# Two of down's four chunks as rounded products, and a new order at merge's start

## The chip, the cores and the metric

The kernel runs on one core of a Trainium2 chip. The metric is the device time of one execution in microseconds (us).

## The reference

Two transformer-like blocks over 1024 tokens of width 1024, in float32. The first has attention and two convolution branches in two layers. The second has three sequence branches (state space, stick-breaking attention, gated delta net), which are merged with gates, and behind them a mixture of 32 experts. What the change touches is the merge and the experts:

```python
branch_proj = jnp.einsum("bsie,ied->bsid", branches, w_branch[l])
gates = jax.nn.sigmoid(br_gate).reshape(bsz, s, N_BRANCH, d)      # br_gate: columns of h @ w_in
merged = jnp.sum(gates * branch_proj, axis=2)
...
def expert_block(args):                                           # xi: 128 tokens x 1024
    xi, e = args
    return (jax.nn.silu(xi @ w_gate[e]) * (xi @ w_up[e])) @ w_down[e]
yb = lax.map(expert_block, (xb, block_expert))
```

Each token goes to two experts. Tokens are sorted by expert and padded to blocks of 128. w_gate and w_up are 1024 x 512 for an expert, w_down is 512 x 1024.

## The kernel before, in words

All large products but down's are done as **three products of rounded parts**: each float32 operand is split into a rounded part (`_hi`, type fp32r, made by ScalarE or GpSimd) and the rest (`operand - hi`, made by VectorE or GpSimd). `split_matmul` (lines 434 to 436) then issues rest x hi, hi x rest and hi x hi into the same PSUM bank. Down runs as plain FP32 products (line 3507).

**experts** (from line 3366). 32 fixed blocks, one for each expert, are unrolled (`FIXED`); blocks that are needed beyond these run in pairs in a loop on the engines. In this execution it makes one turn, so 34 blocks run. Every engine has its own program, and only semaphores tie them together.

- SP loads for each block w_gate, w_up and w_down, 2 MB each (line 3415), into two buffers of each (`wg`, `wu`, and `wd`, which lies in `h_t`). The rows go round the partitions, `(k p) n -> p k n`: partition p gets rows p, 128 + p and so on. It waits on `used` (a count of the pieces that TensorE has finished) or on `d_made`.
- GpSimd gathers the block's 128 rows of tokens into `xb`.
- TensorE goes, for block b: `gate_up(b)`, `turn_a(b - 1)` (four transposes of the activations, line 3497), `turn_x(b + 1)` (eight transposes of the next tokens, line 3474), `down(b - 1)`. Down thus lies one block behind.
- gate and up are eight **pieces** of two 128-row chunks each: 0 to 3 gate, 4 to 7 up. ScalarE rounds a piece into one of four slots of `expert_hi` (`RING`, line 3540), VectorE makes its rest in place (line 3605). A slot is free when the piece four places before has been used.
- ScalarE's order in a step: round pieces 4 to 7, silu (`gate`), round the next block's pieces 0 to 2, `keep_a` (the transposed activations out of PSUM, line 3558), `round_x`, round the next piece 3.
- VectorE's order: rests of pieces 4 to 7 and of the next 0 to 2, `multiply` (line 3620), `rest_x`, the rest of the next piece 3, `keep_rows` (down's result out of PSUM, line 3627).

After the fixed blocks ScalarE does, in a row, store(30), keep_a(31) and store(31), and likewise at the end of the loop's turn.

**merge** (from line 2918) multiplies for each of three branches the gate columns of w_in with h, and w_branch with the branch y, on TensorE: eight gate chunks and then four branch chunks for each half of the tokens. The first gate weights come in four quarters; ScalarE rounds each (`round_first`, line 420), VectorE makes its rest (`rest_first`, line 426). The branch y is rounded in eight pieces into free columns of x_r and h_r (line 3020); the rests are made in place (line 3039). The first branch product waits for all eight. GpSimd splits all other weights (lines 2977 and 2980).

Of the kernel before, what the change touches and what calls it, by code (L numbers as in the profile page):

```python
# [7 lines left out]
ALU = mybir.AluOpType  # L8
# [2904 lines left out]
def merge(nc, k, a, dst):  # L2913
# [5 lines left out]
    with ExitStack() as es, stage(nc, names) as s, nc.Block() as block:  # L2919
# [91 lines left out]
        @block.scalar  # L3011
        def _(act):
            for i in range(NB):
                if i:
                    act.wait_ge(s.products, 8 + 32 * i)
                else:
                    for q in range(QUARTERS):
                        round_first(nc, act, s, hi[:, 0, 0:DK, :], w[:, 0, 0:DK, :], q)
                for n in range(2 * BK):
                    nc.scalar.activation(y_hi(n), y_half(k.y, i, n), ACT.Copy).then_inc(s.y_rounded, 1)  # L3020
                def turn(m):
                    for u in range(2):
                        for b in range(2):
                            q = 2 * u + b
                            act.wait_ge(s.products, m * 8 + (32 * i + 8 + 2 * q + 1))
                            act.wait_ge(s.multiplied, m * 4 + (16 * i + q + 3))
                            nc.scalar.activation(sg[b][:, :], gp[q][:, :], ACT.Sigmoid).then_inc(s.sigmoided, 1)  # L3027
                turns(act, i, turn)

        @block.vector  # L3030
        def _(dve):
            dve.sem_inc(s.multiplied, 4)
            dve.sem_inc(s.summed, 1)
            for i in range(NB):
                for q in range(0 if i else QUARTERS):
                    rest_first(nc.vector, s, rest[:, 0, 0:DK, :], w[:, 0, 0:DK, :], hi[:, 0, 0:DK, :], q)
                for n in range(2 * BK):
                    dve.wait_ge(s.y_rounded, 2 * BK * i + n + 1)
# [319 lines left out]
def prefetch_experts(nc, k, a, r):  # L3358


    for u in range(2):
        for dst, src, sem in ((r.wg[u], a.w_gate_2, r.gate_in[u]), (r.wu[u], a.w_up_2, r.up_in[u])):
            nc.sync.dma_start(dst[:, :, :], src[0, u].rearrange("(k p) n -> p k n", p=P)).then_inc(sem, 16)


def experts(nc, k, a, r):
# [5 lines left out]
    FIXED, PIECES, RING = N_EXPERTS, 8, 4  # L3372

    def count(b, per, extra):

        turn, base = b
        return base * per + extra if turn is None else turn * (2 * per) + (base * per + extra)

# [3 lines left out]
    with ExitStack() as es:  # L3382
        def sb(n, shape, dt=F32):
# [4 lines left out]
                 "used silu_done mult_done a_made a_kept d_made d_kept stored0 stored1")  # L3388
        with stage(nc, names) as s, nc.Block() as block:
# [4 lines left out]
            wd = [flat_h[:, u * FK * D:(u + 1) * FK * D].rearrange("p (k n) -> p k n", n=D) for u in range(2)]  # L3394
            idx = r.idx
# [4 lines left out]
            sg, at = sb("sg", [P, FF]), sb("abt", [P, FK, P])  # L3400
            ab, yb = two("ab", [P, FF]), two("yb", [P, D])
# [6 lines left out]
            def weights(u, p, rest):  # L3408
                plain, view = (r.wg[u], r.wg_r[u]) if p < 4 else (r.wu[u], r.wu_r[u])
                return (view if rest else plain)[:, 2 * (p % 4):2 * (p % 4) + 2, :]  # L3410

            @block.sync
            def _(sp):
                def load(dst, src, e, sem):
                    sp.dma_start(dst, src[bass.ds(e, 1)].rearrange("o (k p) n -> p (o k) n", p=P)).then_inc(sem, 16)

                def load_up(b, u, e):
                    sp.wait_ge(s.used, count(b, 8, 4 - 2 * PIECES))
                    load(r.wg[u][:, :, :], w_gate, e, r.gate_in[u])
                    sp.wait_ge(s.used, count(b, 8, 8 - 2 * PIECES))  # L3420
                    load(r.wu[u][:, :, :], w_up, e, r.up_in[u])
# [44 lines left out]
            def _(pe):  # L3466
                def turn_x(b, u):
                    pe.wait_ge(gathered[u], count(b, 8, 16 - 8 * u))
                    for half in range(2):
                        if later(b):  # L3470
                            pe.wait_ge(s.x_rest, count(b, 2, half - 1))
                        for q in range(4):
                            c = 4 * half + q
                            m = nc.tensor.transpose(xp[half][:, q, :], xb[u][:, c * P:(c + 1) * P], k.ident)
                        m.then_inc(s.xt_made, 1)

                def gate_up(b, u):
                    pe.wait_ge(s.x_rest, count(b, 2, 2))
                    for p in range(PIECES):
# [4 lines left out]
                        pe.wait_ge(s.w_rest, count(b, PIECES, p + 1))  # L3484
                        for jj in range(2):
                            j = 2 * (p % 4) + jj
                            m = split_matmul(nc, (gp if p < 4 else up)[:, :], (x_hi[:, j, :], x_rest[:, j, :]),
                                             (w_hi[:, p % RING, jj, :], weights(u, p, True)[:, jj, :]),
# [3 lines left out]
                def turn_a(b, u):  # L3492
                    pe.wait_ge(s.mult_done, count(b, 1, 1))
                    if later(b):
                        pe.wait_ge(s.a_kept, count(b, 1, 0))
                    for q in range(FK):
                        m = nc.tensor.transpose(ap[:, q, :], ab[u][:, q * P:(q + 1) * P], k.ident)
                    m.then_inc(s.a_made, 1)

                def down(b, u):  # L3500
                    pe.wait_ge(s.a_kept, count(b, 1, 1))
                    pe.wait_ge(down_in[u], count(b, 8, 16 - 8 * u))
                    for half in range(2):
                        if later(b):
                            pe.wait_ge(s.d_kept, count(b, 2, half - 1))
                        for j in range(FK):
                            m = nc.tensor.matmul(dp[half][:, :], at[:, j, :], wd[u][:, j, half * 512:(half + 1) * 512],  # L3507
                                                 start=j == 0, stop=j == FK - 1)
# [23 lines left out]
            def _(act):  # L3532
                def round_weights(b, u, p):
                    if p == 0:
                        act.wait_ge(r.gate_in[u], count(b, 8, 16 - 8 * u))
                    if p == 4:
                        act.wait_ge(r.up_in[u], count(b, 8, 16 - 8 * u))
                    if p >= RING or later(b):
                        act.wait_ge(s.used, count(b, PIECES, p - RING + 1))
                    nc.scalar.activation(w_hi[:, p % RING, :, :], weights(u, p, False), ACT.Copy).then_inc(s.w_hi, 1)  # L3540
# [7 lines left out]
                def gate(b):  # L3548
                    act.wait_ge(s.used, count(b, PIECES, 4))
# [4 lines left out]
                def keep_a(b):  # L3554
# [3 lines left out]
                    nc.scalar.activation(at[:, :, :], ap[:, :, :], ACT.Copy).then_inc(s.a_kept, 1)  # L3558
# [11 lines left out]
                def step(this, before, after, next_weights, last, u):  # L3570
# [12 lines left out]
                    if next_weights:  # L3583
                        round_weights(after, 1 - u, 3)
# [4 lines left out]
                store((None, FIXED - 2), 0)  # L3589
                keep_a((None, FIXED - 1))  # L3590
                store((None, FIXED - 1), 1)
                with act.Fori(0, turns) as i:
# [4 lines left out]
                    store((i, FIXED), 0)  # L3597
                    keep_a((i, FIXED + 1))
# [3 lines left out]
            def _(dve):  # L3602
                def take_rest(b, u, p):
                    dve.wait_ge(s.w_hi, count(b, PIECES, p + 1))
                    nc.vector.tensor_tensor(weights(u, p, True), weights(u, p, False), w_hi[:, p % RING, :, :].bitcast(F32),  # L3605
                                            ALU.subtract).then_inc(s.w_rest, 1)

# [7 lines left out]
                def multiply(b, u):  # L3615
                    dve.wait_ge(s.silu_done, count(b, 1, 1))
                    dve.wait_ge(s.used, count(b, PIECES, 8))
# [28 lines left out]
                for b in range(FIXED):  # L3646
                    step((None, b), (None, b - 1) if b else None, (None, b + 1), b < FIXED - 1, b % 2)
                keep_rows((None, FIXED - 1), 1)
                with dve.Fori(0, turns) as i:
                    for p in range(4):  # L3650
                        take_rest((i, FIXED), 0, p)
                    for u in range(2):
                        step((i, FIXED + u), (i, FIXED) if u else None, (i, FIXED + u + 1), u == 0, u)
                    keep_rows((i, FIXED + 1), 1)
# [201 lines left out]
```

## Time and profile before

| | |
|---|---|
| median of 3 runs | 4471.29 us (4468.15 to 4476.75) |
| the profiled execution | 4473.15 us, its span 4471.3 us |
| mean granted clock of TensorE | 0.931 |
| TensorE busy | 3903.1 us, 87% |
| VectorE busy | 2278.8 us, 51% |
| ScalarE busy | 1472.3 us, 33% |
| DMA | 470.30 MB, mean 105 GB/s |

The profile is of one execution. A busy TensorE is not one at its peak, since a matmul's end is modelled and the next begins before it. So a product's cost is read from start to start. The granted clock is 1.00 at 2.4 GHz and 0.50 at 1.2 GHz. An idle time is told with what ended it.

### The profile page before, as it was taken

What the parts mean: (1) busy time and instruction counts of PE and PEld (TensorE: products, weight loads), DVE (VectorE), ACT (ScalarE), POOL (GpSimd) and SP (SyncE); (2) the same over time, 40 slices, a digit from 0 to 9 for tenths busy, and PEclk for the clock granted to TensorE, in tenths of its full rate; (3) what the DMA queues carried; (4) which work ended last, traced back from release to release, by engine and by line L of the source; (5) the groups of instructions that cost most, each with busy time, mean ns of one, the idle gap of its engine ahead of it and who ended that gap; (6) DMA issues with size and microseconds to landing.
All of it is one profiled execution on the core that took longest, in us unless ns stands there. A gap on an engine that the chain in (4) does not pass through costs nothing. (4 is left out here: it accounts for less than half of the span.)

```text
span 4471.3 us, 42204 instructions
## 1 busy us (share of the span) xinstructions
PE 3903.1 (87%) x16003; PEld 2776.6 (62%) x16003; DVE 2278.8 (51%) x2747; ACT 1472.3 (33%) x2447; POOL 862.4 (19%) x386
## 2 busy tenths in 40 slices
PE   5998799989698799997867889887999997999995
PEld 2886455567486355564635866574777765666663
DVE  6563566651392566632338426435022335666655
ACT  3112455530211445422141235414011124555541
POOL 0342200002252200011311011135343320000001
PEclk8999899989899799988988999998999998999997
DMA  5111122222111112122312112140333246999994
GB/s 226 34 38 26 26 85 85 85 97 94 45 47 31 26 57 62 62 80 71 43 15 66 48 39 20 19 38 15 43 43 42 52 146 258 381 381 382 382 345 171
DMA packets 331488, 470.30 MB, mean 105 GB/s; under 512 B 40125, under 2 KB 195106, under 8 KB 329762
## 3 DMA queue, kind: packets, MB, share of 16 engines
q1 hardware_dynamic: 319058, 423.17, 32.1%
q0 software_dynamic: 7344, 26.74, 1.6%
q10 hardware_dynamic: 4896, 17.83, 1.0%
q8 instruction: 122, 2.00, 0.2%
q14 instruction: 68, 0.56, 0.0%
HBM read 395.87 MB, written 71.83 MB: 105 GB/s over the span
## 5 line engine op out<-in xcount | busy, mean ns | idle before, releaser
L1217 PE MATMUL values<-probs,vp 128*128 128x512 f32 x672 | 349.9, 602 | 12.0 <-issue 6.4
L1303 ACT ACTIVATE probs<-scores 128x512 f32<-128x512 f32 (+1 forms) x336 | 196.0, 583 | 311.3 <-PE scores L436 309.6
L1520 POOL TENSOR_TENSOR out_hi<-out_w,ones 128x1024 fp32r<-128x1024 f32 x21 | 51.1, 2433 | 1124.2 <-DMA out_w<-in_w_out 1095.9
L434 PE MATMUL scores<-q_hi,k_rest 97*128 97x512 f32 (+1 forms) x336 | 263.6, 785 | 0.0
L776 DVE SCALAR_TENSOR_TENSOR conv_out<-conv_in,vectors,conv_out 128x1295 f32<-128x1295 f32 (+1 forms) x120 | 256.2, 2135 | 4.3
L3507 PE MATMUL dp<-h_t,abt 128*128 128x512 f32 x544 | 241.9, 597 | 3.1 <-ACT abt L3558 3.1
L3540 ACT ACTIVATE expert_hi<-wu 128x1024 fp32r<-128x1024 f32 x136 | 144.6, 1063 | 243.8 <-PE gp L436 243.8
L434 PE MATMUL gates_ps<-x_t_r,gates_w_r 128*128 128x512 f32 (+1 forms) x560 | 210.4, 376 | 11.2 <-POOL gates_w_r L426 11.2
L1384 DVE TENSOR_REDUCE mx<-made 128x1 f32<-128x640 f32 (+1 forms) x272 | 203.8, 794 | 28.7 <-PE made L1153 28.1
L435 PE MATMUL gates_ps<-h_t_r,gates_hi 128*128 128x512 f32 (+1 forms) x560 | 209.9, 375 | 0.0
L436 PE MATMUL gates_ps<-x_t_r,gates_hi 128*128 128x512 f32 (+1 forms) x560 | 209.7, 374 | 0.0
L3605 DVE TENSOR_TENSOR wu_r<-wu,expert_hi 128x1024 fp32r<-128x1024 f32 x136 | 166.7, 1226 | 77.0 <-ACT expert_hi L3540 68.9
L434 PE MATMUL out_ps<-h_t_r,out_w_r 128*128 128x512 f32 (+1 forms) x448 | 172.7, 385 | 20.2 <-DVE out_w_r L426 16.0
L3605 DVE TENSOR_TENSOR wg_r<-wg,expert_hi 128x1024 fp32r<-128x1024 f32 x136 | 165.9, 1225 | 21.4 <-ACT expert_hi L3540 10.1
L434 PE MATMUL merge_g<-x_t_r,merge_w_r 128*128 128x512 f32 x384 | 156.9, 408 | 21.8 <-POOL merge_w_r L2980 13.4
L3507 PEld LDWEIGHTS dp<-h_t,abt 128*128 128x128 f32 x544 | 100.6, 190 | 119.2 <-issue 114.0
L436 PE MATMUL out_ps<-h_t_r,out_hi 128*128 128x512 f32 (+1 forms) x448 | 170.8, 381 | 0.0
L1153 PE MATMUL made<-k_hi,q_hi 96*128 96x512 f32 (+2 forms) x528 | 128.4, 360 | 34.6 <-ACT k_hi L1266 17.2
L1217 PEld LDWEIGHTS values<-probs,vp 128*128 128x128 f32 x672 | 111.4, 190 | 74.9 <-issue 42.7
L3027 ACT ACTIVATE merge_sg<-merge_g 128x512 f32<-128x512 f32 x48 | 28.7, 599 | 388.5 <-PE merge_g L436 388.5
L435 PE MATMUL merge_g<-h_t_r,merge_hi 128*128 128x512 f32 x384 | 155.6, 405 | 0.0
L436 PE MATMUL merge_g<-x_t_r,merge_hi 128*128 128x512 f32 x384 | 155.4, 405 | 0.0
(604 smaller groups left out, 9686.5 us busy)
## 6 DMA issues: line engine op xcount, KB each, us to landing
wg<-in_w_gate SPq DMA_DIRECT2D x34, 2048.0 KB, 10.3
wu<-in_w_up SPq DMA_DIRECT2D x34, 2048.0 KB, 11.9
h_t<-in_w_down SPq DMA_DIRECT2D x34, 2048.0 KB, 10.2
slot_rows<-zero_rows SPq DMA_DIRECT2D x16, 1536.0 KB, 9.9
ahead_w<-in_w_ada SPq DMA_DIRECT2D x48, 512.0 KB, 3.9
slot_rows<-yb ACTq DMA_DIRECT2D x34, 512.0 KB, 8.3
gates_w<-in_w_in SPq DMA_DIRECT2D x26, 512.0 KB, 4.0
open_w<-in_w_mod SPq DMA_DIRECT2D x8, 1536.0 KB, 17.1
```

The source lines that it names most:

```text
L434: nc.tensor.matmul(out, lhs[1], rhs[0], start=start, stop=False, **kw)
L435: nc.tensor.matmul(out, lhs[0], rhs[1], start=False, stop=False, **kw)
L436: return nc.tensor.matmul(out, lhs[0], rhs[0], start=False, stop=stop, **kw)
L776: step(nc.vector.scalar_tensor_tensor(o, i, wt, o, ALU.mult, ALU.add))
L1153: x = nc.tensor.matmul(out[:, c:c + w], q_hi[g % 2][0:QK, j * P:(j + 1) * P], k_hi[g % 2][0:QK, keys], start=True, stop=True)
L1217: nc.tensor.matmul(O[b % 2][:, 0:w], vp[g // 2 % 2][:, kb, g % 2 * VD:g % 2 * VD + P], pr[m % 3][:, 0:w], start=kb == 0, stop=kb == nk - 1 ...
L1303: nc.scalar.activation(pr[m % 3][:, 0:w], S[m % 2][:, 0:w], ACT.Exp, scale=scale).then_inc(s.exped, 1)
L1384: nc.vector.tensor_reduce(mx[:, p, j:j + 1], src, AX.X, ALU.max).then_inc(s.maxed, 1)
L1520: nc.gpsimd.tensor_tensor(hi[:, c, :, :], wt[:, c, :, :], all_ones(k), ALU.mult).then_inc(s.split, 1)
L3507: m = nc.tensor.matmul(dp[half][:, :], at[:, j, :], wd[u][:, j, half * 512:(half + 1) * 512], start=j == 0, stop=j == FK - 1)
L3540: nc.scalar.activation(w_hi[:, p % RING, :, :], weights(u, p, False), ACT.Copy).then_inc(s.w_hi, 1)
L3605: nc.vector.tensor_tensor(weights(u, p, True), weights(u, p, False), w_hi[:, p % RING, :, :].bitcast(F32), ALU.subtract).then_inc(s.w_rest, 1)
```

## The change

- **Down.** Chunks 0 and 1 of w_down (pieces 8 and 9 of a block, 128x1024 each) are rounded and multiplied as three products; chunks 2 and 3 stay FP32 products. Their pieces go through the same ring of four, between piece 7 of the next block and pieces 0 of the block after that. `piece(b, p)` numbers all pieces in that order, and all counts on `used`, `w_hi` and `w_rest` go by it.
- **The activations.** keep_a writes two halves, `at_hi` (rounded) and `at`; VectorE makes `at_rest` (`rest_a`). Down waits for both.
- **Orders.** ScalarE: ..., gate, round down's two pieces, the next pieces 0 and 1, keep_a, round_x, the next pieces 2 and 3. VectorE: rests of 4 to 7, of down's two, of the next 0 and 1, multiply, rest_a, rest_x, rests of the next 2 and 3, keep_rows.
- **Layout.** All three expert weights are loaded as `(p k) n -> p k n`: partition p gets k rows that lie together, 16 KB. To match, turn_x and turn_a transpose every eighth or fourth column (`each_nth`).
- **merge.** For the first branch the first four pieces of y are rounded ahead of the first quarter of weights, and the other four between the quarters, on ScalarE and VectorE alike.

```diff
             for i in range(NB):
-                else:
-                    for q in range(QUARTERS):
-                        round_first(nc, act, s, hi[:, 0, 0:DK, :], w[:, 0, 0:DK, :], q)
                 for n in range(2 * BK):
+                    if i == 0 and n >= BK:
+                        round_first(nc, act, s, hi[:, 0, 0:DK, :], w[:, 0, 0:DK, :], n - BK)
                     nc.scalar.activation(y_hi(n), y_half(k.y, i, n), ACT.Copy).then_inc(s.y_rounded, 1)
...
+    def each_nth(x, n, i):
+        return x[:, :].rearrange("p (m n) -> p n m", n=n)[:, i, :]
+    def piece(b, p):
+        turn, base = b
+        if turn is not None:
+            return turn * (2 * STEP) + (FIXED * STEP + PIECES * (base - FIXED) + p if p < PIECES else
+                                        FIXED * STEP + 2 * PIECES + SPLIT * (base - FIXED) + p - PIECES)
+        if p < PIECES:
+            return max(STEP * base - SPLIT, 0) + p
+        return STEP * base + STEP + p - (SPLIT if base < FIXED - 1 else STEP)
...
-                    sp.dma_start(dst, src[bass.ds(e, 1)].rearrange("o (k p) n -> p (o k) n", p=P)).then_inc(sem, 16)
+                    sp.dma_start(dst, src[bass.ds(e, 1)].rearrange("o (p k) n -> p (o k) n", p=P)).then_inc(sem, 16)
...
                 def down(b, u):
+                    pe.wait_ge(s.a_kept, count(b, 2, 2))
+                    pe.wait_ge(s.a_rest, count(b, 1, 1))
                     pe.wait_ge(down_in[u], count(b, 8, 16 - 8 * u))
+                    if later(b):
+                        pe.wait_ge(s.d_kept, count(b, 2, 0))
+                    for j in range(SPLIT):
+                        pe.wait_ge(s.w_rest, piece(b, PIECES + j) + 1)
+                        for half in range(2):
+                            m = split_matmul(nc, dp[half][:, :], (at_hi[:, j, :], at_rest[:, j, :]),
+                                             (w_hi[:, ring(b, PIECES + j), half, :], weights(u, PIECES + j, True)[:, half, :]),
+                                             start=j == 0, stop=False)
+                        m.then_inc(s.used, 1)
                     for half in range(2):
-                        for j in range(FK):
+                        for j in range(SPLIT, FK):
...
                 def round_weights(b, u, p):
                     if p >= RING or later(b):
-                        act.wait_ge(s.used, count(b, PIECES, p - RING + 1))
+                        act.wait_ge(s.used, piece(b, p) - RING + 1)
...
                     gate(this)
+                    if before:
+                        round_down(before, 1 - u)
                     if next_weights:
-                        for p in range(3):
+                        for p in range(2):
                             round_weights(after, 1 - u, p)
                     if before:
                         keep_a(before)
                     round_x(after)
                     if next_weights:
-                        round_weights(after, 1 - u, 3)
+                        for p in range(2, 4):
+                            round_weights(after, 1 - u, p)
...
+                def rest_a(b):
+                    dve.wait_ge(s.a_kept, count(b, 2, 2))
+                    nc.vector.tensor_tensor(at_rest[:, :, :], ap[:, 0:SPLIT, :], at_hi[:, :, :].bitcast(F32), ALU.subtract)\
+                        .then_inc(s.a_rest, 1)
...
                     for p in range(4, 8):
                         take_rest(this, u, p)
+                    if before:
+                        rest_down(before, 1 - u)
                     if next_weights:
-                        for p in range(3):
+                        for p in range(2):
                             take_rest(after, 1 - u, p)
                     multiply(this, u)
+                    if before:
+                        rest_a(before)
                     rest_x(after)
                     if next_weights:
-                        take_rest(after, 1 - u, 3)
+                        for p in range(2, 4):
+                            take_rest(after, 1 - u, p)
...
                 store((None, FIXED - 2), 0)
+                round_down((None, FIXED - 1), 1)
                 keep_a((None, FIXED - 1))
```

## Rows read from the trace of the kernel before

**Rows 1.** The page's slices, TensorE: busy tenths, 40 slices of the span.

```profile
PE   5998799989698799997867889887999997999995
```

**Rows 2.** Table by stretch: us; busy us and count by engine; PEclk, DMA share, GB/s.

```profile
4000.43:4019.72 19.29, 19.29 (x78) 13.35 (x77) 13.08 (x13) 10.32 (x12) 0.94 (x1) 1.00 1.03 382
```

**Rows 3.** Timeline of one expert: start us, us, engine, line, operation, [idle before <-releaser].

```profile
4000.02 0.80 PE L434 MATMUL gp<-expert_hi,x_rest 128*128 128x512 f32 x1
...
4005.95 0.39 PE L434 MATMUL up<-expert_hi,x_rest 128*128 128x512 f32 x1
...
4010.27 1.06 ACT L3540 ACTIVATE expert_hi<-wg 128x1024 fp32r<-128x1024 f32 x1 [0.31 <-PE up L436]
...
4011.22 0.40 PE L436 MATMUL up<-expert_hi,x_hi 128*128 128x512 f32 x1
...
4011.65 0.37 SPq L3415 DMA_DIRECT2D wu<-in_w_up  x1
...
4011.89 1.04 PE L3474 MATMUL xp<-mats,xb 128*128 128x128 f32 x8
...
4012.77 7.11 PE L3507 MATMUL dp<-h_t,abt 128*128 128x512 f32 x16
...
4013.28 0.19 PEld L3507 LDWEIGHTS dp<-h_t,abt 128*128 128x128 f32 x1 [0.24 <-issue]
...
4018.86 0.19 PEld L3507 LDWEIGHTS dp<-h_t,abt 128*128 128x128 f32 x1 [0.24 <-issue]
...
4019.32 0.80 PE L434 MATMUL gp<-expert_hi,x_rest 128*128 128x512 f32 x1
```

**Rows 4.** Groups, 4000 to 4300 us: xcount | busy us, mean ns | idle before.

```profile
L3540 ACT ACTIVATE expert_hi<-wg 128x1024 fp32r<-128x1024 f32 x63 | 66.9, 1062 | 8.9 <-PE up L436 8.9
...
L3605 DVE TENSOR_TENSOR wg_r<-wg,expert_hi 128x1024 fp32r<-128x1024 f32 x62 | 76.0, 1226 | 9.0 <-ACT expert_hi L3540 3.4
...
L3620 DVE TENSOR_TENSOR ab<-up,sg 128x512 f32<-128x512 f32 x15 | 10.3, 684 | 0.0
```

**Rows 5.** Timeline of merge's start.

```profile
3110.15 0.42 ACT L420 ACTIVATE merge_hi<-merge_w 128x256 fp32r<-128x256 f32 x1 [5.97 <-DMA merge_w<-in_w_in]
...
3110.60 0.43 DVE L426 TENSOR_TENSOR merge_w_r<-merge_w,merge_hi 128x256 fp32r<-128x256 f32 x1 [4.97 <-ACT merge_hi L420]
...
3115.52 4.69 DVE L3039 TENSOR_TENSOR branches_r<-branches,x_t_r 128x512 fp32r<-128x512 f32 x4
...
3120.14 8.93 DVE L3039 TENSOR_TENSOR branches_r<-branches,h_t_r 128x512 fp32r<-128x512 f32 x4
...
3129.12 0.80 PE L434 MATMUL merge_b<-x_t_r,merge_w_r 128*128 128x512 f32 x1 [9.66 <-DVE branches_r L3039]
```

**Rows 6.** Timeline of TensorE: first products behind four idle times.

```profile
2897.74 0.50 PE L434 MATMUL ssm_ps<-x_t_r,ssm_w_r 128*128 128x512 f32 x1 [2.49 <-POOL ssm_w_r L494]
...
2989.58 0.50 PE L434 MATMUL ssm_ps<-x_t_r,ssm_w_r 128*128 128x512 f32 x1 [1.91 <-POOL ssm_w_r L494]
...
3749.67 0.50 PE L434 MATMUL gp<-expert_hi,x_rest 128*128 128x512 f32 x1 [2.97 <-DVE x_rest L3612]
...
4377.16 0.49 PE L434 MATMUL gp<-expert_hi,x_rest 128*128 128x512 f32 x1 [2.12 <-DVE x_rest L3612]
```

**Rows 7.** Table by stretch: the 3.7 us behind each of the four.

```profile
2897.74:2901.40 3.66, 3.66 (x9) 2.88 (x10) 3.66 (x5) 0.00 (x0) 0.55 (x1) 0.55 0.53 102
2989.58:2993.40 3.82, 3.82 (x10) 2.98 (x11) 0.00 (x0) 0.00 (x0) 0.00 (x0) 0.59 1.02 51
3749.67:3753.40 3.73, 3.73 (x16) 3.11 (x17) 1.97 (x2) 1.74 (x2) 0.00 (x0) 1.00 1.00 313
4377.16:4380.90 3.74, 3.74 (x16) 3.11 (x17) 1.88 (x2) 1.75 (x2) 0.00 (x0) 1.00 0.00 0
```

**Rows 8.** Timeline of TensorE: down of the last fixed block.

```profile
4349.52 0.70 PE L3507 MATMUL dp<-h_t,abt 128*128 128x512 f32 x1 [1.42 <-ACT abt L3558]
```

**Rows 9.** Timeline of TensorE: first transposes of the expert stage.

```profile
3726.85 1.97 PE L3474 MATMUL xp<-mats,xb 128*128 128x128 f32 x8 [11.63 <-DMA xb<-token_rows,slot_tokens]
```

More of the change, by code:

```diff
@@ L3034, in _ @@
             for i in range(NB):
-                for q in range(0 if i else QUARTERS):
-                    rest_first(nc.vector, s, rest[:, 0, 0:DK, :], w[:, 0, 0:DK, :], hi[:, 0, 0:DK, :], q)
                 for n in range(2 * BK):
+                    if i == 0 and n >= BK:
+                        rest_first(nc.vector, s, rest[:, 0, 0:DK, :], w[:, 0, 0:DK, :], hi[:, 0, 0:DK, :], n - BK)
                     dve.wait_ge(s.y_rounded, 2 * BK * i + n + 1)
@@ L3377, in count, with ring @@
         return base * per + extra if turn is None else turn * (2 * per) + (base * per + extra)
+    def each_nth(x, n, i):
[8 more added lines that the diff above has]
+        return STEP * base + STEP + p - (SPLIT if base < FIXED - 1 else STEP)
+    def ring(b, p):
+        return piece((0, b[1]) if b[0] is not None else b, p) % RING
     def later(b, than=0):
@@ L3387, in experts @@
         names = ("down_in0 down_in1 idx_copied gathered0 gathered1 xt_made x_hi x_rest w_hi w_rest "
-                 "used silu_done mult_done a_made a_kept d_made d_kept stored0 stored1")
+                 "used silu_done mult_done a_made a_kept a_rest d_made d_kept stored0 stored1")
         with stage(nc, names) as s, nc.Block() as block:
@@ L3394, in experts @@
             wd = [flat_h[:, u * FK * D:(u + 1) * FK * D].rearrange("p (k n) -> p k n", n=D) for u in range(2)]
+            flat_h_r = k.h_r[:, :, :].rearrange("p a b -> p (a b)")
+            wd_r = [flat_h_r[:, u * FK * D:(u + 1) * FK * D].rearrange("p (k n) -> p k n", n=D) for u in range(2)]
             idx = r.idx
@@ L3408, in weights @@
             def weights(u, p, rest):
+                if p >= PIECES:
+                    return (wd_r if rest else wd)[u][:, p - PIECES, :].rearrange("p (a n) -> p a n", a=2)
                 plain, view = (r.wg[u], r.wg_r[u]) if p < 4 else (r.wu[u], r.wu_r[u])
@@ L3473, in turn_x @@
                             c = 4 * half + q
-                            m = nc.tensor.transpose(xp[half][:, q, :], xb[u][:, c * P:(c + 1) * P], k.ident)
+                            m = nc.tensor.transpose(xp[half][:, q, :], each_nth(xb[u], DK, c), k.ident)
                         m.then_inc(s.xt_made, 1)
@@ L3483, in gate_up @@
                             pe.wait_ge(s.mult_done, count(b, 1, 0))
-                        pe.wait_ge(s.w_rest, count(b, PIECES, p + 1))
+                        pe.wait_ge(s.w_rest, piece(b, p) + 1)
                         for jj in range(2):
@@ L3537, in round_weights, with round_down @@
                         act.wait_ge(r.up_in[u], count(b, 8, 16 - 8 * u))
+                    if p == PIECES:
+                        act.wait_ge(down_in[u], count(b, 8, 16 - 8 * u))
                     if p >= RING or later(b):
-                        act.wait_ge(s.used, count(b, PIECES, p - RING + 1))
-                    nc.scalar.activation(w_hi[:, p % RING, :, :], weights(u, p, False), ACT.Copy).then_inc(s.w_hi, 1)
+                        act.wait_ge(s.used, piece(b, p) - RING + 1)
+                    nc.scalar.activation(w_hi[:, ring(b, p), :, :], weights(u, p, False), ACT.Copy).then_inc(s.w_hi, 1)
+                def round_down(b, u):
+                    for j in range(SPLIT):
+                        round_weights(b, u, PIECES + j)
                 def round_x(b):
@@ L3548, in gate @@
                 def gate(b):
-                    act.wait_ge(s.used, count(b, PIECES, 4))
+                    act.wait_ge(s.used, piece(b, 3) + 1)
                     if later(b):
@@ L3603, in take_rest, with rest_down @@
                 def take_rest(b, u, p):
-                    dve.wait_ge(s.w_hi, count(b, PIECES, p + 1))
-                    nc.vector.tensor_tensor(weights(u, p, True), weights(u, p, False), w_hi[:, p % RING, :, :].bitcast(F32),
+                    dve.wait_ge(s.w_hi, piece(b, p) + 1)
+                    nc.vector.tensor_tensor(weights(u, p, True), weights(u, p, False), w_hi[:, ring(b, p), :, :].bitcast(F32),
                                             ALU.subtract).then_inc(s.w_rest, 1)
+                def rest_down(b, u):
+                    for j in range(SPLIT):
+                        take_rest(b, u, PIECES + j)
+                def rest_a(b):
+                    dve.wait_ge(s.a_kept, count(b, 2, 2))
+                    nc.vector.tensor_tensor(at_rest[:, :, :], ap[:, 0:SPLIT, :], at_hi[:, :, :].bitcast(F32), ALU.subtract)\
+                        .then_inc(s.a_rest, 1)
                 def rest_x(b):
@@ L3616, in multiply @@
                     dve.wait_ge(s.silu_done, count(b, 1, 1))
-                    dve.wait_ge(s.used, count(b, PIECES, 8))
+                    dve.wait_ge(s.used, piece(b, 7) + 1)
                     if later(b, 1):
@@ L3647, in _ @@
                     step((None, b), (None, b - 1) if b else None, (None, b + 1), b < FIXED - 1, b % 2)
+                rest_down((None, FIXED - 1), 1)
+                rest_a((None, FIXED - 1))
                 keep_rows((None, FIXED - 1), 1)
```

33 lines of the change are left out of this document (21 added, 12 removed).

## The prediction

> **What bounds the kernel now.** I read four views. First the page's slices: TensorE is busy for 90% or more in the last fifth of the span but for its end [rows 1]. That stretch is the expert stage. A table of one expert's period there, from one first gate product to the next, shows TensorE busy for all of 19.29 us at a granted clock of 1.00; VectorE is busy for 13.08 us, ScalarE for 10.32 us, and the DMA engines are occupied throughout at 382 GB/s [rows 2]. Then the timeline of that expert, to see which of the two full resources decides [rows 3]. TensorE's pieces follow one another without a wait: 48 gate and up products, 12 transposes, 8 FP32 products of down (16 records), next expert. No operand or load is waited for, so TensorE sets the period and the DMA hides behind it. Last, the group table for the durations of ScalarE and VectorE [rows 4].
>
> **One expert, step by step.** The 24 up products start from 4005.95 to 4011.22: 5.27/23 = 0.229 us each. The weight loads of down stand at 4013.28 and, thirteen records later, at 4018.86: 5.58/13 = 0.429 us a record, and two records make a product: 0.858 us [rows 3]. Two of down's four chunks, for two halves, are four such products. As three rounded products each they cost 4 x 3 x 0.229 = 2.75 us in place of 3.43 us: TensorE gains 0.68 us an expert.
>
> What this asks of the other engines is two more pieces to round (1.062 us each on ScalarE), two more rests (1.226 us each on VectorE) [rows 4], keep_a in two halves, and rest_a. For the last two the nearest rows are 128x256 elements: 0.42 us on ScalarE, 0.43 us on VectorE [rows 5]. VectorE's sum becomes 13.08 + 2.45 + 0.43 = 16.0 us and ScalarE's about 12.7 us: neither is full. What matters is the order.
>
> Down now needs `a_rest`. VectorE runs in order, and ahead of rest_a in its step stand the rests of down's two pieces, of the next expert's pieces 0 and 1, and multiply. The next expert's piece 1 stands four places behind this expert's piece 7 in the ring, so ScalarE may round it only when TensorE has used piece 7. In the old order piece 7 freed the slot of piece 3, which came last, behind the x operations; nothing on down's path waited for it. The moment shows in the queue of SP, which waits for the same count: 4011.65 [rows 3]. From there: rounding piece 1, 1.06; its rest, 1.23; multiply, 0.68 [rows 4]; rest_a, 0.43 [rows 5]; four hand-offs, 0.1 in all (the ACT row at 4010.27 and its like follow their releasers by less). Sum 3.5 us, so down can start at 4015.15. keep_a is done by about 4013.6 and does not decide. TensorE, which has only the 12 transposes left, now starts down at 4012.77 [rows 3]: it would stand still for 2.38 us. Queued behind that wait on TensorE is all of the next expert. Net per expert: +2.38 - 0.68 = **+1.70 us**. This holds for the 30 fixed blocks that have both an expert before and pieces to round for one after: +51 us.
>
> The rest of the next step is not late: pieces 2 and 3 wait for down's two pieces to be used (about 4016.7 and 4018.1), and their rests end near 4019.1 and 4020.5, while gate needs them 2.7 and 4.1 us after 4021.4. The loads wait for the same events and get more time: 7.3 MB (382 GB/s x 19.29 us) [rows 2] in 21 us is 350 GB/s.
>
> **TensorE's clock.** The trace has four idle times of TensorE between 1.9 and 3.0 us behind dense products [rows 6]. After two of them (2.49 and 1.91 us) the granted clock of the next 3.7 us was 0.55 and 0.59; after two (2.97 and 2.12 us) it stayed at 1.00, the upper level, 2.4 GHz [rows 7]. A fall costs 3.66 x 0.45 or 3.82 x 0.41, about 1.6 us. The bounds for 30 waits are none (0) and all (48 us). The rows split evenly, and nothing ties the wait to one side: I take half, **+24 us**.
>
> **Last down of the fixed blocks and of the two dynamic ones.** Here nothing covers the new steps. ScalarE must store, then round two pieces (2.12 us) and keep two halves (0.84 for 0.60), VectorE takes rest_a (0.43), and the last rest is hidden by keep_a only in part (0.4). TensorE's wait of 1.42 us at 4349.52 [rows 8] grows by about 3.2 us; less 0.68, +2.5 us, twice: +5 us. At that length I count the clock's fall both times, +3 us. Where a block has no next pieces to round, its own chain is multiply behind piece 7 and rest_a behind keep_a: down at 4013.4, +0.6 - 0.7, nothing.
>
> **Strided reads.** The weights now come as 16 KB per partition, and the transposes read every eighth (x) or fourth (a) element of a row. The 12 transposes take from 4011.45 (the last up product's start plus 0.23) to 4012.77, 0.11 us each [rows 3]. No row shows a strided one. Low bound: as now. High bound: the 0.43 us of the widest FP32 record, +3.8 us an expert, which would pass the 2.38 us wait by 1.5 us. I take at most a doubling, +1.3 us, which the wait covers: 0. Without that cover it would cost 33 x 1.3 = 43 us.
>
> The Trainium skill (SBUF — State Buffer, section Door 1: The DMA port swizzle) says that a read which goes to a new 16-byte line with each access pays a penalty, and x's step is 32 bytes. No run here shows it yet; by that rule the transposes are slower and the time goes toward the third rival.
>
> **The head.** The first gather of x lands late today (TensorE waits 11.63 us for it [rows 9]) because down's two loads are on the rings. With 16 KB runs beside 4 KB rows it can get a smaller share, 0 to 4 us: +2 us.
>
> **Merge.** Today ScalarE and VectorE finish the first weights before they touch y, and the last four rests of y run beside POOL's big split: 8.93 us against 4.69 us for the four before. TensorE waits 9.66 us for them [rows 5]. In the new order four y pieces are done while the first quarter is still loading (ScalarE waits 5.97 us for it), and one goes between each quarter and the next, which land 1.5 us apart, while a quarter and a y piece take 0.42 + 0.55 on ScalarE and 0.43 + 0.7 on VectorE. The last y rest ends near 3117 even at the shared 1.2 us, ahead of gate's end at 3119.5. The whole wait goes, and the clock's fall behind it (1.6 us): **-11 us**. If the last rest still met POOL's big split, 2.2 us of that would stay.
>
> **Sum.** The profiled execution took 4473.15 us (its span 4471.3), 1.9 us above the median of the runs. 4473.2 - 11 + 51 + 24 + 5 + 3 + 2 = 4547, less 1.9: **4545 us**.
>
> **Rivals.**
> 1. The clock never falls, the rest as above: 4545 - 27 = 4518 us. For it speak the two kept gaps, both in this stage and both right behind transposes [rows 7]; against it, the shorter gap that fell. All fall: 4569 us. These are the ends of the forecast, not other mechanisms.
> 2. Faster: down does not wait for rest_a. If rest_a's chain ended before the transposes, 33 x 0.68 = 22 us and merge's 11 us would be gained, with nothing else changed: 4438 us. It decides from a wait of about 0.7 us an expert down. For it: VectorE is idle for 6 us of each period [rows 2]. Against it: that idle time lies ahead of piece 7, and piece 1, multiply and rest_a are in program order behind it.
> 3. Strided transposes at the high bound: another 1.5 x 31 = 47 us, 4592 us. For it: a step of 32 bytes. Against it: each transpose would have to become four times as long.
> 4. The transfers bound the stage: the rate would have to fall under 350 GB/s with the longer runs; at 340 a period is 21.5 us instead of 21.0, 15 us more, inside the range. For it: the DMA has little slack now. Against: fewer, longer pieces.
>
> **How the numbers follow.** Forecast (the wait is there; some part of the gaps lowers the clock) 0.84; rival 2 0.08; rival 3 0.05; rival 4 0.03. The range reaches from no fall at all, 4518 less the head, the falls' share in the tail and 5 us for hand-offs, to all falls plus the head's bound: 4505 to 4576. About a tenth of the forecast lies outside; with rivals 2 and 3, two in ten are left out. 0.2% (9 us) is what a measurement of this kernel can tell from no change. Faster is rival 2 and little else, 0.09; within 0.2% 0.02, a wait of about 0.7 us; slower 0.89.
>
> **What would show it.** In the expert stage a period of 21 to 23 us; TensorE idle about 2.4 us ahead of down's first rounded product, released by VectorE's rest of abt; the granted clock below 1.00 in the stage; DMA below 350 GB/s. In merge, no wait of TensorE for `branches_r` at the first branch product. I am wrong if rest_a stands ahead of TensorE's last transpose, if the clock takes another share of the waits, or if the transposes stretch past 2.4 us more.

## The result and the profile after

The changed kernel takes 4519.41 us (median, 4518.85 to 4523.67, 4 runs) where the kernel before takes 4474.02 (4468.15 to 4482.03, 4 runs): ratio 1.0103, 95% interval [1.0089, 1.0116]. It is slower by about 45 us; the forecast was 74 us above the median shown. The profiled execution took 4518.85 us with a span of 4517.0, so 45.7 us more of span than before.

TensorE's slices say where to look: the full row at the end of [rows 1] is now broken up.

```profile
PE   5998799988798799996966799888999968989985
```

The timeline of one expert after the change, as in [rows 3]: start, duration, engine, line, operation, and in brackets the idle time before with its releaser. (SPq is the queue of SP.)

```profile
4038.88 0.40 PE L436 MATMUL up<-expert_hi,x_hi 128*128 128x512 f32 x1
...
4039.31 0.33 SPq L3438 DMA_DIRECT2D wu<-in_w_up  x1
...
4039.32 1.06 ACT L3580 ACTIVATE expert_hi<-wg 128x1024 fp32r<-128x1024 f32 x1 [0.27 <-PE up L436]
...
4039.59 1.06 PE L3503 MATMUL xp<-mats,xb 128*128 128x128 f32 x8
...
4041.55 0.68 DVE L3679 TENSOR_TENSOR ab<-up,sg 128x512 f32<-128x512 f32 x1
...
4042.15 0.41 DVE L3664 TENSOR_TENSOR abt_rest<-ap,abt_hi 128x256 fp32r<-128x256 f32 x1
...
4042.66 0.47 PE L434 MATMUL dp<-expert_hi,abt_rest 128*128 128x512 f32 x1 [2.02 <-issue]
```

Piece 7 is used at 4039.31 (SP's row, which waits for the same count), ScalarE rounds the next expert's piece 1 at once, VectorE makes its rest, multiplies and only then makes rest_a, which ends at 4042.56. TensorE begins down 0.1 us later, at 4042.66, after 2.02 us of nothing. The profile writes "issue" as the releaser, but the end of rest_a is the last event ahead of that start. From the release to down are 3.35 us.

The table of stretches (us; busy us and count of PE, PEld, DVE, ACT and POOL; PEclk, DMA share, GB/s), first of one period, then of the 3.7 us behind a wait. The third and fourth are waits of the fixed blocks after which the clock fell, the last two those of the fixed blocks' end and of the loop's.

```profile
4028.12:4048.98 20.86, 18.84 (x82) 14.24 (x81) 15.68 (x16) 12.51 (x15) 1.53 (x1) 1.00 0.90 353
4063.53:4067.20 3.67, 3.67 (x14) 2.70 (x15) 2.00 (x3) 1.66 (x2) 0.00 (x0) 1.00 1.02 434
4084.38:4088.05 3.67, 3.67 (x11) 2.90 (x12) 1.86 (x3) 1.06 (x1) 0.00 (x0) 0.68 1.02 438
4296.14:4299.80 3.66, 3.66 (x11) 2.93 (x12) 1.74 (x3) 1.06 (x1) 0.00 (x0) 0.67 1.03 441
4391.03:4394.70 3.67, 3.67 (x9) 2.93 (x10) 0.00 (x0) 0.00 (x0) 0.00 (x0) 0.50 1.07 454
4443.89:4447.55 3.66, 3.66 (x9) 2.89 (x10) 0.00 (x0) 0.00 (x0) 0.00 (x0) 0.53 0.00 0
```

The period is 20.86 us against 19.29 [rows 2]. Of the 29 intervals between the 30 waits 23 are 20.86 us and six are 22.42 to 22.46: in those six the granted clock was below its upper level behind the wait. They cost 1.56 to 1.60 us each and come regularly: the 3rd, 7th, 12th, 17th, 22nd and 27th.

TensorE's rows at the two ends of the expert stage, which answer to [rows 8] and [rows 9]:

```profile
3709.54 0.69 PE L3503 MATMUL xp<-mats,xb 128*128 128x128 f32 x2 [14.93 <-DMA xb<-token_rows,slot_tokens]
...
4391.03 0.77 PE L434 MATMUL dp<-expert_hi,abt_rest 128*128 128x512 f32 x1 [4.62 <-DVE abt_rest L3664]
...
4443.89 0.60 PE L434 MATMUL dp<-expert_hi,abt_rest 128*128 128x512 f32 x1 [4.89 <-DVE abt_rest L3664]
```

Merge's start, against [rows 5]:

```profile
3102.85 0.42 ACT L420 ACTIVATE merge_hi<-merge_w 128x256 fp32r<-128x256 f32 x1 [1.44 <-DMA merge_w<-in_w_in]
...
3107.57 0.69 DVE L3038 TENSOR_TENSOR branches_r<-branches,h_t_r 128x512 fp32r<-128x512 f32 x1
...
3109.48 1.28 POOL L2980 TENSOR_TENSOR merge_w_r<-merge_w,merge_hi 128x512 fp32r<-128x512 f32 x1
...
3112.11 0.39 PE L434 MATMUL merge_b<-x_t_r,merge_w_r 128*128 128x512 f32 x1
```

The last rest of y ends at 3108.26, ahead of GpSimd's rest at 3109.48, and the first branch product has no wait in front of it.

The two spans, cut at the same instructions, differ so:

| stretch | before | after | difference | forecast |
|---|---|---|---|---|
| up to merge's first product (same code) | 3111.17 | 3103.87 | -7.3 | 0 |
| merge's first 72 products, with the wait for y | 31.47 | 19.62 | -11.9 | -11 |
| rest of merge, up to the output product (same code) | 415.99 | 410.97 | -5.0 | 0 |
| routing (same code) | 52.62 | 56.12 | +3.5 | 0 |
| from routing's end to the first gate product: the gather | 23.63 | 26.92 | +3.3 | +2 |
| expert stage | 683.41 | 746.57 | +63.2 | +83 |

The output product and the end of the kernel, some 97 and 56 us, are left out of the table: they differ by 0.1 us each. The growth of the expert stage is 30 x 1.57 = 47.1 of waits, net of what the rounded products save; 9.5 of lower clock in six intervals of the fixed blocks (forecast 24); and at the ends 3.20 + 3.24 of longer waits (4.62 and 4.89 us, before 1.42 and 1.65), less 2 x 0.68, plus 3.67 x 0.50 and 3.66 x 0.47 of clock, 8.6 (forecast 8). That is 65.2, 2.0 more than measured.

### The profile page after: what moved, and what is told of

It reads as the page before. It is cut to its first block and busy times, and to the rows that moved or that the text cites. A ratio compares the mean times of both kernels' runs of the same rounds, so it can differ in the third digit from the quotient of the medians.

```text
span 4517.0 us, 42758 instructions
## 1 busy us (share of the span) xinstructions
PE 3894.9 (86%) x16139; PEld 2812.2 (62%) x16139; DVE 2351.5 (52%) x2849; ACT 1546.3 (34%) x2549; POOL 878.5 (19%) x386
## 3 DMA queue, kind: packets, MB, share of 16 engines
q8 instruction: 123, 2.02, 0.2%
## 5 line engine op out<-in xcount | busy, mean ns | idle before, releaser
L3580 ACT ACTIVATE expert_hi<-wg 128x1024 fp32r<-128x1024 f32 x136 | 143.0, 1058 | 122.4 <-PE dp L436 91.4
L3473 POOL DMA_INDIRECT xb<-token_rows,slot_tokens x33 | 48.4, 1466 | 659.3 <-PE xp L3503 592.7
```

The costliest lines, as they stand in the source:

```text
L3473: pool.indirect_dma_start(xb[u][:, :], None, r.rows, bass.IndirectOffsetOnAxis(ap=at.bitcast(U32), axis=0)).then_inc(gathered[u], 16)
L3580: nc.scalar.activation(w_hi[:, ring(b, p), :, :], weights(u, p, False), ACT.Copy).then_inc(s.w_hi, 1)
```

## The experiments

The theory: TensorE waits for rest_a, which stands behind work that is released late; the lower clock follows from the wait. The rivals: strided transposes or longer runs of the loads make the period, or the loads' rate is a ceiling that any shorter period meets.

**Merge's order alone.** The kernel before with this hunk only, likewise on VectorE:

```diff
-                else:
-                    for q in range(QUARTERS):
-                        round_first(nc, act, s, hi[:, 0, 0:DK, :], w[:, 0, 0:DK, :], q)
                 for n in range(2 * BK):
+                    if i == 0 and n >= BK:
+                        round_first(nc, act, s, hi[:, 0, 0:DK, :], w[:, 0, 0:DK, :], n - BK)
```

> The kernel before with the new order at merge's start alone. Theory (VectorE's last rests of y beside GpSimd's split were the wait): TensorE's wait of 9.66 us and the lowered clock behind it go, 11 to 12 us less than before, ratio 0.997 to 0.998. Rival (the wait only moves on, to GpSimd's weights): no more than 3 us less.

Measured: 4462.88 us (11 runs) against 4472.11 (23 runs), ratio 0.9979 [0.9970, 0.9988], 9.2 us less. Its trace at merge's start:

```profile
3117.44 1.81 DVE L3038 TENSOR_TENSOR branches_r<-branches,h_t_r 128x512 fp32r<-128x512 f32 x1
...
3121.34 0.39 PE L434 MATMUL merge_b<-x_t_r,merge_w_r 128*128 128x512 f32 x1
```

The last rest took 1.81 us here, against 0.69 in the changed kernel, and still ends at 3119.25, 2.1 us before it is needed. The wait of 9.66 us is gone, so this part of the change is a gain.

**The layout alone.** The kernel before with the weights as `(p k)` and the strided transposes, down still in FP32:

```diff
-  src[bass.ds(e, 1)].rearrange("o (k p) n -> p (o k) n", p=P)
+  src[bass.ds(e, 1)].rearrange("o (p k) n -> p (o k) n", p=P)
...
-  m = nc.tensor.transpose(xp[half][:, q, :], xb[u][:, c * P:(c + 1) * P], k.ident)
+  m = nc.tensor.transpose(xp[half][:, q, :], each_nth(xb[u], DK, c), k.ident)
```

> The kernel before with the new layout of the expert weights alone: 16 KB runs and transposes of every eighth or fourth column; down is all FP32, nothing covers the transposes. Theory (a strided transpose costs TensorE next to nothing; the longer runs delay what shares the rings with them, 3.5 us in the routing stage and 3.3 us at the first gather): 5 to 9 us more than before, and an expert's period of 19.3 us. Rival (strided reads double a transpose): a period of 20.6 us, 44 us more. Second rival (longer runs make the loads faster): no more than before.

Measured: 4473.72 us (11 runs), ratio 1.0005 [0.9994, 1.0016], 1.6 us more, inside the noise and less than expected: the routing stage, which was expected to lose 3.5 us, took 50.5 us where the kernel before took 52.6. Of its trace the group of the transposes (count, busy us, mean ns), one period, and the first transposes of the stage:

```profile
L3478 PE MATMUL xp<-mats,xb 128*128 128x128 f32 x123 | 16.3, 275 | 0.0
...
L3478 PEld LDWEIGHTS xp<-mats,xb 128*128 128x128 f32 x124 | 15.3, 193 | 0.0
```

```profile
3999.00:4018.31 19.31, 19.31 (x78) 13.50 (x77) 13.09 (x14) 10.32 (x12) 0.94 (x1) 1.00 0.97 381
```

```profile
3723.55 0.69 PE L3478 MATMUL xp<-mats,xb 128*128 128x128 f32 x2 [14.82 <-DMA xb<-token_rows,slot_tokens]
```

The strided weight loads last 193 ns each where the same group had 141 before, but TensorE's period is 19.31 us against 19.29: the loads run beside the matmuls and stay hidden but for 0.02 us. What the layout does cost is the first gather's wait, 14.82 us for 11.63 [rows 9]. The Trainium skill (SBUF — State Buffer, section Door 1: The DMA port swizzle) says that each access which crosses to a new 16-byte line pays a penalty. The longer weight loads agree with it, and next to nothing of it reaches the period.

**Multiply behind rest_a.** The changed kernel, one line of VectorE's step moved:

```diff
-                    multiply(this, u)
                     if before:
                         rest_a(before)
+                    multiply(this, u)
```

> The changed kernel with VectorE's multiply behind rest_a, nothing else. Theory (TensorE waits for rest_a, and what stands ahead of it in VectorE's queue is the price): the wait and the period are shorter by multiply's 0.68 us, 20.2 us; 30 times that, 20 us less than the changed kernel, and up to 9 us more if no wait lowers the clock: 4490 to 4500 us. Rival (the wait is for down's pieces, the load or the transposes): the same time as the changed kernel, 4519 us.

Measured: 4488.23 us (6 runs), ratio 1.0036 [1.0024, 1.0048], 2 us below what was expected. VectorE's order and TensorE's wait:

```profile
4051.63 0.42 DVE L3664 TENSOR_TENSOR abt_rest<-ap,abt_hi 128x256 fp32r<-128x256 f32 x1
...
4051.96 0.68 DVE L3679 TENSOR_TENSOR ab<-up,sg 128x512 f32<-128x512 f32 x1
...
4052.14 0.47 PE L434 MATMUL dp<-expert_hi,abt_rest 128*128 128x512 f32 x1 [1.43 <-issue]
```

The wait falls by 0.59 us to 1.43, and TensorE starts 0.09 us behind rest_a's end while multiply is still running: rest_a is the releaser. All 29 intervals are 20.25 to 20.27 us, so no wait lowered the clock. 30 x 0.59 + 9.5 = 27 us come from these two, and by 27.1 us the expert stage of this profile is shorter than that of the changed kernel; the medians differ by 31.

**Rest_a behind rest_x.** The same step, changed the other way:

```diff
+                    rest_x(after)
                     if before:
                         rest_a(before)
-                    rest_x(after)
```

> The changed kernel with rest_a behind rest_x, so that 1.28 us more stand ahead of it in VectorE's queue. Theory (rest_a's place in the queue is TensorE's wait): the wait grows from 2.02 to 3.30 us and an undisturbed period from 20.86 to 22.14 us: 38 us more than the changed kernel, 4557 us if as few waits lower the clock as there (6 of 30), up to 4595 us if all do. Rival (the wait is set by something else): 4519 us.

Measured: 4597.27 us (4 runs) against 4485.38 for the kernel before beside it, ratio 1.0249 [1.0222, 1.0277]; by that ratio some 4585 on the 4474 of the first table, inside what was expected. (Beside the experiments above and the next one the kernel before took 4472.11 us; beside this one and the two behind the next it took 4485.38. Between these groups only ratios and rows compare.) One wait, and the table of the 3.7 us behind it:

```profile
4056.12 0.42 DVE L3664 TENSOR_TENSOR abt_rest<-ap,abt_hi 128x256 fp32r<-128x256 f32 x1
...
4056.63 0.47 PE L434 MATMUL dp<-expert_hi,abt_rest 128*128 128x512 f32 x1 [3.22 <-issue]
```

```profile
4056.63:4060.30 3.67, 3.67 (x10) 2.90 (x11) 0.18 (x1) 1.06 (x1) 0.00 (x0) 0.59 0.95 403
```

The wait grows by 1.2 us, the undisturbed period too (22.05 us), and now 25 of 29 intervals are 23.6 us, with a fallen clock.

**Transposes of the activations early.** The changed kernel with turn_a ahead of piece 5 of the next expert, and keep_a and rest_a between down's two pieces, so that nothing of down stands behind piece 7:

```diff
                     for p in range(PIECES):
+                        if p == 5 and before:
+                            turn_a(before, 1 - u)
...
-                        round_down(before, 1 - u)
+                        round_weights(before, 1 - u, PIECES)
+                        keep_a(before)
+                        round_weights(before, 1 - u, PIECES + 1)
...
-                        rest_down(before, 1 - u)
+                        take_rest(before, 1 - u, PIECES)
+                        rest_a(before)
+                        take_rest(before, 1 - u, PIECES + 1)
```

> The changed kernel with turn_a of the block before put ahead of piece 5 of gate_up, keep_a between the roundings of down's two pieces, and rest_a between their rests, ahead of the next pieces and of multiply. Theory (order, not work, makes the wait): TensorE waits for nothing in a period, 18.6 us, 2.2 us less than 20.86 and no lowered clock: 75 us less than the changed kernel, 4440 to 4450 us, under the kernel before. Rival (the loads bind below a period of 19.25 us, 7.35 MB at the 382 GB/s of before): 4460 to 4470 us. Second rival (VectorE, with 16 us of work, cannot keep up): over 4470 us.

Measured: 4441.97 us (4 runs), ratio 0.9930 [0.9915, 0.9945]. Of the timeline of one expert, and the table of 540 us of fixed blocks:

```profile
4005.74 0.42 DVE L3662 TENSOR_TENSOR abt_rest<-ap,abt_hi 128x256 fp32r<-128x256 f32 x1
...
4007.89 1.04 PE L3503 MATMUL xp<-mats,xb 128*128 128x128 f32 x8
...
4008.69 0.48 PE L434 MATMUL dp<-expert_hi,abt_rest 128*128 128x512 f32 x1
...
4010.39 0.68 DVE L3677 TENSOR_TENSOR ab<-up,sg 128x512 f32<-128x512 f32 x1
```

```profile
3760.00:4300.00 540.00, 540.00 (x2321) 410.49 (x2319) 450.74 (x465) 362.84 (x435) 27.64 (x30) 1.00 0.98 387
```

rest_a ends 2.5 us before down needs it, and TensorE is busy for all of the 540 us at a clock of 1.00. The period is 18.63 us: 0.66 under the old one, where the rounded products were to save 0.68. The expert stage takes 671.2 us, 75.4 less than in the changed kernel. So the arithmetic of the change was worth what the forecast gave it, and the order spent it and more. The edit moves turn_a, keep_a and rest_a together; what each of the three gives was not tried.

**The same with the old layout.** The experiment above with `(k p)` and plain column slices:

```diff
-  src[bass.ds(e, 1)].rearrange("o (p k) n -> p (o k) n", p=P)
+  src[bass.ds(e, 1)].rearrange("o (k p) n -> p (o k) n", p=P)
...
-  m = nc.tensor.transpose(ap[:, q, :], each_nth(ab[u], FK, q), k.ident)
+  m = nc.tensor.transpose(ap[:, q, :], ab[u][:, q * P:(q + 1) * P], k.ident)
```

> The kernel with turn_a early and rest_a ahead of the next pieces, and with the weights in the old layout (2 and 4 KB runs, plain transposes). Theory A (the transfers still have slack at a period of 18.63 us): the same period, and the first gather lands 3.3 us earlier: 4436 to 4442 us. Theory B (the 382 GB/s of before are what 2 and 4 KB runs reach): the loads fall behind, TensorE waits for them in the later blocks, a period of up to 19.25 us: 4447 to 4461 us. Then the longer runs are what lets the shorter period stand.

Measured: 4443.04 us (4 runs), ratio 0.9904 [0.9876, 0.9932]. By that ratio it is some 4431 on the 4474 of the first table, below what Theory A expected. The table of the fixed blocks, of their first 240 us and of the same stretch of the kernel before, and the first transposes:

```profile
3760.00:4300.00 540.00, 540.00 (x2327) 407.23 (x2326) 451.91 (x466) 363.76 (x438) 27.56 (x30) 1.00 1.02 388
3760.00:4000.00 240.00, 240.00 (x1033) 180.88 (x1032) 200.84 (x207) 161.10 (x194) 12.18 (x13) 1.00 1.03 396
```

```profile
3760.00:4300.00 540.00, 540.00 (x2131) 373.85 (x2130) 366.33 (x365) 289.20 (x337) 26.22 (x28) 1.00 1.03 380
```

```profile
3712.49 0.90 PE L3503 MATMUL xp<-mats,xb 128*128 128x128 f32 x3 [12.27 <-DMA xb<-token_rows,slot_tokens]
```

TensorE is full again, in a period of 18.58 us, with 388 GB/s in place of 380 (396 in the first 240 us) at the old runs of 2 and 4 KB: the rate before the change was no ceiling, it was what TensorE asked for, though the DMA engines were shown as fully busy then too. The gather's wait is back near the old one.

**The ends too.** The early transposes, and the end steps mended: ScalarE rounds down's pieces and keeps the last activations ahead of a store, VectorE makes down's rests ahead of keep_rows.

```diff
-                store((None, FIXED - 2), 0)
                 round_down((None, FIXED - 1), 1)
                 keep_a((None, FIXED - 1))
+                store((None, FIXED - 2), 0)
...
+                    if not next_weights:
+                        rest_down(this, u)
```

> The kernel with turn_a early, and behind the last fixed block and the loop's turn ScalarE rounds down's two pieces and keeps the activations ahead of the store of the block before, and VectorE takes the two rests ahead of keep_rows. Theory (the two waits of 4.6 and 4.9 us there are the new steps with nothing to cover them): they shrink to about 1.3 us, 6.9 us in all, and up to 3 us more where the clock no longer falls: 4432 to 4436 us. Rival (stores come later and their buffers hold up the end): no gain.

Measured: 4435.49 us (4 runs), ratio 0.9887 [0.9863, 0.9912]. The two last downs:

```profile
4316.19 0.47 PE L434 MATMUL dp<-expert_hi,abt_rest 128*128 128x512 f32 x1 [1.25 <-DVE abt_rest L3662]
...
4362.65 0.49 PE L434 MATMUL dp<-expert_hi,abt_rest 128*128 128x512 f32 x1 [1.42 <-DVE abt_rest L3662]
```

The waits are 1.25 and 1.42 us, where the changed kernel had 4.62 and 4.89. The expert stage takes 659.1 us, 12.0 less than with the transposes alone. By the ratio the kernel would take some 4424 on the 4474 of the first table, less than expected, and its interval overlaps with that of the old layout above, so the gain of the ends is read from the rows.

**Both, in the old layout.** Its edit is the last one on the version with plain slices:

```diff
-  m = nc.tensor.transpose(xp[half][:, q, :], each_nth(xb[u], DK, c), k.ident)
+  m = nc.tensor.transpose(xp[half][:, q, :], xb[u][:, c * P:(c + 1) * P], k.ident)
...
-                store((None, FIXED - 2), 0)
                 round_down((None, FIXED - 1), 1)
                 keep_a((None, FIXED - 1))
+                store((None, FIXED - 2), 0)
```

> The kernel with turn_a early and the two ends reordered, in the old layout of the weights. Theory (the layout gives nothing here: the old one stood a period of 18.58 us with no wait for a load, and only the first gather tells the two apart): 2 to 5 us less than in the new layout, 4430 to 4434 us. Rival (the longer runs pay at the ends, where loads are waited for): 4435 us or more.

Measured: 4427.21 us (5 runs) against 4476.57 (9 runs), ratio 0.9892 [0.9878, 0.9906], 49 us less than the kernel before and some 92 less than the changed one, and 3 us below what was expected. Its head:

```profile
3705.57 1.97 PE L3503 MATMUL xp<-mats,xb 128*128 128x128 f32 x8 [11.77 <-DMA xb<-token_rows,slot_tokens]
```

The gather waits 11.77 us, as before. Against the version with the new layout the ratios to the kernel before overlap, so the 3 us at the head can be read from the rows but not from the times.

## Why the prediction was right or wrong, point by point

- **TensorE sets the expert stage, the DMA hides:** right. Full rows of TensorE at 381 to 388 GB/s stand in three kernels with periods from 18.58 to 19.31 us. The fourth rival, transfers that bound the stage, is out with it.
- **Rounded products save 0.68 us an expert:** right, 0.66 in the version where nothing waits, and 0.71 with the old layout.
- **TensorE waits for rest_a:** right in place and releaser, shown by moving rest_a one place each way. The size was 2.38 us forecast and 2.02 measured; the net +1.70 became +1.57 an expert, 47 us in place of 51. The chain of 3.5 us was a little too long: it took 3.35 us, since VectorE's instructions start before the end of the one ahead (multiply at 4041.55 with 0.68, rest_a at 4042.15), and I had added full durations with hand-offs on top. The other 0.2 us of the wait is no gain: the profile counts the idle time from the modelled end of the last transpose, 1.33 us behind the release, and I had counted from where down starts today, 1.12 us behind it. The undisturbed period, 20.86 us, lies just under the 21 to 23 that were named as the sign.
- **The clock's fall, half of the waits, +24 us:** this term of the sum is the step that failed. Six of 29 intervals show it: 9.5 us. The price of a fall was right (1.56 to 1.60 us against 1.6). The share was wrong: I took it from four single gaps of 1.9 to 3.0 us, which split evenly. They are not all that the trace has (the first row here is one more), and others of nearly the length of the wait split as evenly. In these four places of the kernel before TensorE was idle for 1.96, 1.85, 1.89 and 1.85 us behind dense products; the table has the 3.7 us behind each:

```profile
2075.34 1.09 PE L652 MATMUL rm_ps<-rm_sq,ones 128*128 128x512 f32 x1 [1.96 <-ACT rm_sq L629]
...
2359.58 0.67 PE L1865 MATMUL g_row<-ug,ones 128*128 128x512 f32 x1 [1.85 <-DVE dec L1943]
...
2936.05 0.50 PE L434 MATMUL ssm_ps<-x_t_r,ssm_w_r 128*128 128x512 f32 x1 [1.89 <-POOL ssm_w_r L494]
...
3483.70 0.50 PE L434 MATMUL merge_g<-x_t_r,merge_w_r 128*128 128x512 f32 x1 [1.85 <-POOL merge_w_r L2980]
```

```profile
2075.34:2079.04 3.70, 3.69 (x5) 1.64 (x6) 3.70 (x7) 2.15 (x5) 0.00 (x0) 0.54 0.00 0
2359.58:2363.28 3.70, 3.45 (x18) 2.26 (x19) 2.69 (x6) 1.45 (x3) 0.00 (x0) 1.00 0.05 11
2936.05:2939.75 3.70, 3.70 (x16) 3.03 (x17) 0.00 (x0) 0.00 (x0) 0.00 (x0) 1.00 1.00 52
3483.70:3487.40 3.70, 3.70 (x12) 2.95 (x13) 0.42 (x1) 0.00 (x0) 0.00 (x0) 0.70 0.94 188
```

The clock fell behind two and stayed up behind two; with the 1.91 and 2.12 us of [rows 6] it fell behind three of six. So no choice among the single gaps of that length gave six of 29, and an even split of a few gaps was too little to price 30 waits. Across the three orders of the change the falls go from none at 1.43 us to six of 29 at 2.02 and 25 of 29 at 3.22. The 15 us between 24 and 9.5 are half of the miss of 28 that the profiled executions show.

- **The first rival, no fall at all:** its 4518 us meets the measured 4519 by luck. The clock did fall, for 9.5 us in the fixed blocks and 3.5 at the ends, and smaller waits and shorter stretches of unchanged code made up for it.
- **The last downs, +5 and +3 us of clock:** right, +5.1 and +3.5.
- **Strided reads, nothing:** right but for 0.02 to 0.05 us a period (19.31 against 19.29, 18.63 against 18.58), and the third rival is out: the weight loads did get longer, by a third or more.
- **The head, +2 us within 0 to 4:** +3.3.
- **Merge, -11 us:** -11.9 in the profile, -9.2 by the runs of that part alone.
- **Not forecast:** the stretches whose code the change leaves alone came out 8.9 us shorter in this execution. In the profiles of the eight experiments the part up to merge's first product, with the same code, takes 3106.67 to 3117.12 us, on both sides of the 3111.17 of before, and routing takes 50.5 to 54.3 us, so the -7.3 and the +3.5 do not come back in kernels that hold most of the change. Runs of the kernel before alone spread over 23 us (4460.79 to 4483.83). The rest of merge takes 407 to 413 us in all eight, so there the 416 of before is the odd one. But the medians differ by 45 us too, and not by the 55 that the other stretches give, so it stays open whether something of the change reaches these stretches.
- **The second rival,** faster without a wait at 4438 us, was wrong for this order of instructions and right as arithmetic: the version with early transposes ran at 4442.

## What to carry to other kernels

Ahead of replacing a slow instruction by several fast ones with helpers on other engines, follow the last helper back to what releases it: here 0.68 us saved per expert was outweighed by a wait of 2.02 us, because one 0.42 us operation stood behind two others that can start only when the last piece has been used. Moving the helper and its source earlier (the transposes, three pieces sooner) turned 45 us lost into some 30 us gained, of which merge's new order is some 9. Where a wait may lower TensorE's clock, a few single gaps do not give the share for one that comes in each period: take none and all as the bounds, and measure.

## What the runs showed of the hardware

The share of waits that lowered the granted clock rose steeply with the wait: 0 of 29 intervals at 1.43 us, 6 at 2.02, 25 at 3.22, all in the same stream of products. The falls are not scattered: at 2.02 us they come every fourth or fifth time, and each costs 1.56 to 1.60 us. The three orders differ in their period as well (20.27, 20.86 and 22.05 us), so that the length of the wait alone sets the share is not shown. Longer weight loads of transposes (141 to 193 ns) cost TensorE 0.02 us of a period. With the longer contiguous runs of the weights, a gather of 4 KB rows beside them landed 3 us later: the stretch from routing's end to the first gate product is 26.8 to 27.0 us in the six kernels with the new layout and 23.4 to 24.3 in the four with the old. And a busy share of the DMA engines of 1.0 was no ceiling: 1.03 stood beside 380 GB/s before and beside 396 with the early transposes in the old layout.
